# State-space layer: chunk states scanned in a turning frame, Toeplitz blocks placed by DMA, scratch moves in quarters

**Profile.** How to read it: one execution, slowest core, us unless ns; L and a number is a source line. 1 busy time by engine, 2 the same in 40 slices (tenths; PEclk the granted TensorE clock), 3 DMA queues, 4 the chain that set the end, 5 groups by cost and what they waited for, 6 DMA issues and landing times.

```text
span 2593.7 us, 29959 instructions
## 1 busy us (share of the span) xinstructions
PE 2371.0 (91%) x10874; PEld 1848.8 (71%) x10874; DVE 928.0 (36%) x1278; ACT 802.0 (31%) x1222; POOL 1046.5 (40%) x516
## 2 busy tenths in 40 slices
PE   6878888999998999989628899999999999999999
PEld 4648766878876888766517678888777546788887
DVE  4747524322214262117470223334125443333300
ACT  3231236222224223222200432222237444322211
POOL 3400045454534646532621435555334101455543
PEclk8978999999999999999756899999999788999999
DMA  2300021233222323224203223333222101233332
GB/s 92 107 17 1 1 68 33 89 94 97 93 81 90 97 89 97 90 84 87 41 0 58 66 86 97 97 97 100 89 83 70 33 1 33 83 96 97 103 101 88
DMA packets 68791, 189.59 MB, mean 73 GB/s; under 512 B 23152, under 2 KB 26096, under 8 KB 68208
## 3 DMA queue, kind: packets, MB, share of 16 engines
q1 hardware_dynamic: 58208, 182.62, 23.4%
q10 hardware_dynamic: 10512, 6.02, 1.0%
HBM read 182.32 MB, written 6.29 MB: 73 GB/s over the span
## 4 chain that ended last, share of the span: by engine, by line
PE 68%; issue 8%; DVE 4%; POOL 4%; ACT 2%; DMA 0%; ACTq 0%; POOLq 0%; DVEq 0%
PE ps L539 55%; POOL w_lo L1056 3%; PE ps L1015 1%; PE ps L913 1%; PE ps L908 1%; PE ps L1024 1%; PE ps L998 1%; PE ps L1003 1%; PE ps L583 1%; PE ps L751 1%; PE ps L774 1%; PE ps L944 1%; PE ps L978 0%; PE ps L888 0%; ACT w_hi L1227 0%
## 5 line engine op out<-in xcount | busy, mean ns | idle before, releaser
L1056 POOL TENSOR_TENSOR w_lo<-w_raw,w_hi 128x1024 fp32r<-128x1024 f32 (+2 forms) x299 | 767.0, 2566 | 1084.4 <-ACT w_hi L1227 1084.4
L539 PE MATMUL ps<-h_hi,w_hi 128*128 128x512 f32 x1536 | 614.9, 400 | 50.8 <-POOL w_lo L1056 21.9
L1227 ACT ACTIVATE w_hi<-w_raw 128x1024 fp32r<-128x1024 f32 (+2 forms) x299 | 329.7, 1103 | 925.4 <-PE ps L539 879.5
L539 PE MATMUL ps<-h_lo,w_hi 128*128 128x512 f32 x1536 | 603.8, 393 | 0.0
L539 PE MATMUL ps<-h_hi,w_lo 128*128 128x512 f32 x1536 | 603.2, 393 | 0.0
L539 PEld LDWEIGHTS ps<-h_hi,w_hi 128*128 128x128 f32 x1536 | 291.7, 190 | 135.0 <-issue 41.8
L539 PEld LDWEIGHTS ps<-h_lo,w_hi 128*128 128x128 f32 x1536 | 292.1, 190 | 62.5 <-issue 3.7
L539 PEld LDWEIGHTS ps<-h_hi,w_lo 128*128 128x128 f32 x1536 | 291.9, 190 | 62.0
L539 PE MATMUL ps<-e_hi,w_hi 128*128 128x512 f32 x352 | 140.6, 399 | 1.6 <-POOL w_lo L1056 1.6
L539 PE MATMUL ps<-e_hi,w_lo 128*128 128x512 f32 x352 | 140.4, 399 | 0.0
L539 PE MATMUL ps<-e_lo,w_hi 128*128 128x512 f32 x352 | 138.8, 394 | 0.0
(11 more groups left out here) (418 smaller groups left out, 3543.8 us busy)
## 6 DMA issues: line engine op xcount, KB each, us to landing
w_raw<-in_w SPq DMA_DIRECT2D x267, 512.0 KB, 3.6
w_raw<-in_w SPq DMA_DIRECT2D x32, 704.0 KB, 4.2
w_raw<-in_w SPq DMA_DIRECT2D x12, 768.0 KB, 4.3
x<-in_x SPq DMA_DIRECT2D x4, 512.0 KB, 5.6
scratch_u<-u_t SPq DMA_DIRECT2D x8, 256.0 KB, 4.7
u_b<-scratch_u SPq DMA_DIRECT2D x16, 128.0 KB, 6.4
scratch_y<-u_b ACTq DMA_DIRECT2D x32, 64.0 KB, 2.3
y_t<-scratch_y ACTq DMA_DIRECT2D x4, 512.0 KB, 3.6
```

The lines of the kernel that those rows point to most:

```text
L539: mm = pe.matmul(out, w[:, slot, w0 + k, 0:m], o[:, k0 + k, :], start=first and k == 0 and n == 0, stop=last and k == k_n - 1 and n == 2)
L1056: pool.tensor_tensor(w_lo[:, slot, 0:k_n, :], w_raw[:, slot, 0:k_n, :], w_hi[:, slot, 0:k_n, :], ALU.subtract).then_inc(lo_done, 1)
L1227: act.activation(w_hi[:, slot, 0:k_n, :], w_raw[:, slot, 0:k_n, :], ACT.Copy).then_inc(hi_done, 1)
```

**Timings so far.**

| what | value |
|---|---|
| time, median of 3 | 2599.68 us |
| profiled execution, its time and span | 2595.47 us, 2593.7 us |
| busy over the span: PE, DVE, ACT, POOL | 91%, 36%, 31%, 40% |
| chain that ended last | PE 68%, issue 8%, DVE 4%, POOL 4% |
| PE busy in 1150 to 1200 us, granted clock | 41.23 of 50 us, 0.93 |
| PE busy in 1225 to 1250 us, granted clock, DMA share | 8.01 of 25 us, 0.64, 0.72 |
| PE busy in 1300 to 1350 us, granted clock | 2.39 of 50 us, 0.50 |
| PE busy in 1350 to 1375 us, granted clock | 25.00 of 25 us, 0.63 |
| PE busy in 1455 to 1475 us, granted clock | 18.58 of 20 us, 1.00 |

**Computes.**

```python
def s5_mixer(h, w_in, lam_re, lam_im, log_step, b_re, b_im, c_re, c_im, d_skip, w_glu):
    u = (h @ w_in).reshape(bsz, seq, 64, 16)               # 64 groups of 16 channels
    step = exp(log_step)[:, None]
    a = exp(lam_re * step) * (cos, sin)(lam_im * step)     # 64 complex states a group
    br, bi = cmul(f_re, f_im, b_re, b_im)                  # f from a and lambda
    def scan_sequence(u_seq):
        bu = einsum('gnk,lgk->lgn', b, u_seq)              # complex
        x = associative_scan(x_l = a * x_{l-1} + bu_l)     # over the 512 tokens
        return einsum('gkn,lgn->lgk', cr, xr) - einsum('gkn,lgn->lgk', ci, xi)
    y = scan_sequence(u) + d_skip * u
    z = gelu(y.reshape(bsz, seq, 1024))
    val, gate = split(z @ w_glu, 2)
    return val * sigmoid(gate)
```

**Change tried.**

- The states are scanned in a frame that turns with the phase of the factor: tables `turn` (made on VectorE by repeated squaring and doubling) turn each chunk state back, two `tensor_tensor_scan` instructions a block run the real recurrence along the chunks, and the same tables turn the result forward. This is done for each of the four blocks; the layouts of `xp` and of the tables have the chunk innermost.
- The Toeplitz blocks are put together by 32 DMAs from `k_lag` into a zeroed `toep`. `k_lag` is made for all groups at once in PSUM, with `d_skip` added on its diagonal, so the separate product with `u` is gone.
- `u` goes through the scratch in four quarters, and the loads and stores of the outputs are issued by the sync queue.
- The power blocks for the inputs are made during the projection (three on VectorE, the fourth on GpSimd); those for the outputs have a buffer each.
- The first two units of `glu` weights are loaded and split during the passage. Output copies from PSUM and the GELU are on ScalarE; VectorE makes the low parts.

```diff
+            def s5_moves():
+                by_token = lambda t, r: t.rearrange("(g k) j c -> j k g c", k=GCH)[r]
+                for b in range(NB):
+                    if b == NB - 1:
+                        for u in (U0["glu"], U0["glu"] + 1):
+                            sp.wait_ge(lo_done, u + 1)
+                            sp.dma_start(w_raw[:, u % 2, 0:8, :].rearrange("p k n -> p (k n)"), t_w[u][:, 0:8 * P])\
+                              .then_inc(raw_in[u % 2], 16)
+                    for k in (2 * b, 2 * b + 1):
+                        sp.wait_ge(acc_free, T0["ssm_in"] + k + 1 + CREDIT)
+                        sp.dma_start(t_scratch_u[k * P:(k + 1) * P].rearrange("d j c -> d (j c)"), u_t[:, k, :])\
+                          .then_inc(u_out, 16)
+                    sp.wait_ge(u_out, 32 * (b + 1))
+                    gs = slice(2 * QB * b, 2 * QB * b + 2 * QB)
+                    for r in range(SUB):
+                        sp.dma_start(u_b[GCH * r:GCH * r + GCH, gs, :], by_token(t_scratch_u, SUB - 1 - r)[:, gs])\
+                          .then_inc(u_in[b], 16)
+                sp.wait_ge(kl_copied, 2)
+                for b in range(NB):
+                    sp.wait_ge(toep_zero, b + 1)
+                    for r in range(SUB):
+                        rows, ks = GCH * (r + 1), slice(GCH * r, GCH * r + GCH)
+                        sp.dma_start(toep[P - rows:P, b, ks, :], k_lag[0:rows, b]).then_inc(toep_in[b], 16)
+                for b in range(NB):
+                    sp.wait_ge(y_copied, 2 * b + 2)
+                    gs = slice(2 * QB * b, 2 * QB * b + 2 * QB)
+                    for r in range(SUB):
+                        sp.dma_start(by_token(t_scratch_y, r)[:, gs], u_b[GCH * r:GCH * r + GCH, gs, :]).then_inc(y_out, 16)
+                    sp.wait_ge(y_out, 16 * SUB * (b + 1))
+                    sp.dma_start(y_t[:, 2 * b:2 * b + 2, :],
+                                 t_scratch_y.rearrange("(t p) j c -> p t (j c)", p=P)[:, 2 * b:2 * b + 2])\
+                      .then_inc(y_in[b], 16)
...
+                def lags():
+                    pe.wait_ge(bp_done[1], 1)
+                    pe.wait_ge(lin_done, 12)
+                    pe.wait_ge(skip_done, 1)
+                    for q in range(NQ):
+                        for comp in range(2):
+                            for gp in range(2):
+                                rows = slice(64 * gp, 64 * gp + 64)
+                                pe.matmul(ps[:, 4 + gp, GCH * q:GCH * q + GCH], b_pow[rows, q // QB, q % QB, comp, :],
+                                          par_b(2 + comp)[rows, q, :], start=q == 0 and comp == 0, stop=False,
+                                          skip_group_check=True)
+                    for gp in range(2):
+                        for n, part in enumerate((rs, skip1)):
+                            mm = pe.matmul(ps[0:GCH, 4 + gp, 256 * n:256 * n + 256], fold[:, :],
+                                           part[:, :].rearrange("p (x g k) -> p g x k", g=2, k=GCH)[:, gp],
+                                           start=False, stop=True, skip_group_check=True)
+                        mm.then_inc(kl_done, 1)
+
+                def outputs(b):
...
+                turned(0)
+                inputs(0)
+                turned(1)
+                inputs(1)
+                turned(2)
+                lags()
+                inputs(2)
+                turned(3)
+                inputs(3)
+                for b in range(NB):
+                    outputs(b)
...
+                def decay(b):
+                    if b >= 2:
+                        act.wait_ge(scan_done, b - 1)
+                    act.activation(decays[:, b % 2, :, 1:NSUB],
+                                   decay8[:, QB * b:QB * b + QB].unsqueeze(2).to_broadcast([P, QB, NSUB - 1]),
+                                   ACT.Copy).then_inc(decay_set, 1)
+
+                def zeros(b):
+                    if b == NB - 1:
+                        act.wait_ge(lt_done, 4 * NB)
+                    act.activation(toep[:, b, 0:(SUB - 1) * GCH, :].rearrange("p r n -> p (r n)"),
+                                   decays[:, 0, 0, 0:1].to_broadcast([P, (SUB - 1) * 256]), ACT.Copy).then_inc(toep_zero, 1)
+
+                def outputs(b):
+                    for n in range(2):
+                        act.wait_ge(y_done, 2 * b + n + 1)
+                        act.activation(u_b[:, 16 * b + n:16 * b + 16:2, :],
+                                       ps[:, 2 + 2 * (b % 2) + n, :].rearrange("p (q c) -> p q c", q=QB), ACT.Copy)\
+                           .then_inc(y_copied, 1)
+
+                def activated(b):
+                    act.wait_ge(y_in[b], 16)
+                    for k in (2 * b, 2 * b + 1):
+                        v = V0["z"] + k
+                        act.wait_ge(val_lo, v + 1)
+                        link(act.activation(z_val[:, v % 2, :].rearrange("p (c j) -> p j c", j=SUB),
+                                            y_t[:, k, :].rearrange("p (j c) -> p j c", j=SUB), ACT.Gelu_apprx_tanh))
+                        act.activation(z_hi[:, k, :], z_val[:, v % 2, :], ACT.Copy).then_inc(val_hi, 1)
+
+                inputs(0)
+                act.wait_ge(decay_zero, 1)
+                decay(0)
+                next_unit("glu")
+                inputs(1)
+                decay(1)
+                inputs(2)
+                for gp in range(2):
+                    act.wait_ge(kl_done, gp + 1)
+                    act.activation(k_lag[:, :, :, gp:2 * QB:2],
+                                   ps[:, 4 + gp, :].rearrange("p (b q k) -> p b k q", b=NB, k=GCH), ACT.Copy)                       .then_inc(kl_copied, 1)
+                zeros(0)
+                zeros(1)
+                decay(2)
+                inputs(3)
+                zeros(2)
+                zeros(3)
+                decay(3)
+                outputs(0)
+                outputs(1)
+                for b in range(NB):
+                    act.wait_ge(toep_in[b], 16 * SUB)
+                activated(0)
+                outputs(2)
+                activated(1)
+                outputs(3)
+                activated(2)
+                activated(3)
...
+            def s5_turns():
+
+                dve.wait_ge(prep_act, 3)
+                tt(decay8[:, :], f(1), f(1), ALU.mult)
+                for _ in range(2):
+                    tt(decay8[:, :], decay8[:, :], decay8[:, :], ALU.mult)
+                unit_square(f(7), f(8), f(4), f(3))
+                unit_square(f(9), f(10), f(7), f(8))
+                unit_square(base8[:, 0, 0, :], base8[:, 0, 1, :], f(9), f(10))
+
+            def s5_bases():
+
+                for n in range(1, 6):
+                    unit_square(base8[:, n, 0, :], base8[:, n, 1, :], base8[:, n - 1, 0, :], base8[:, n - 1, 1, :])
...
+            def turn_level(n, t1, t2):
+
+                w = 1 << n
+                table = [turn[:, :, c] for c in range(2)]
+                new, old = slice(w, 2 * w), slice(0, w)
+                by = [base8[:, n, c, :].rearrange("p (b q) -> p b q", b=NB).unsqueeze(3).to_broadcast([P, NB, QB, w])
+                      for c in range(2)]
+                t1, t2 = (t.rearrange("p (b q c) -> p b q c", b=NB, q=QB) for t in (t1, t2))
+                cmul(*(t[:, :, :, new] for t in table), *(t[:, :, :, old] for t in table), *by, t1, t2)
+
+            def scan(b):
+
+                t, v = sq[:, :, :], stage[:, :, :]
+                turns2 = [turn[:, b, c].rearrange("p q c -> p (q c)").unsqueeze(1).to_broadcast([P, 2, SEQ]) for c in range(2)]
+                if b:
+                    dve.wait_ge(scan_done, b)
+                dve.wait_ge(xi_done, b + 1)
+                xi = ps[:, 6 - 6 * (b % 2):8 - 6 * (b % 2), :]
+                dve.tensor_tensor(v, xi, turns2[0], ALU.mult)
+                dve.tensor_tensor(t, xi, turns2[1], ALU.mult).then_inc(xi_read, 1)
+                dve.wait_ge(xi_read, b + 1)
+                dve.tensor_tensor(v[:, 0, :], v[:, 0, :], t[:, 1, :], ALU.add)
+                link(dve.tensor_tensor(v[:, 1, :], v[:, 1, :], t[:, 0, :], ALU.subtract))
+                dve.wait_ge(decay_set, b + 1)
+                r = decays[:, b % 2].rearrange("p q c -> p (q c)")
+                for c in range(2):
+                    ins = dve.tensor_tensor_scan(t[:, c, :], r, v[:, c, :], 0.0, ALU.mult, ALU.add)
+                link(ins)
+                seen = sq[:, :, :].rearrange("p m (q c) -> p m q c", q=QB)[:, :, :, 0:NSUB - 1]
+                back = stage[:, :, :].rearrange("p m (q c) -> p m q c", q=QB)[:, :, :, 0:NSUB - 1]
+                out = xp[:, QB * b:QB * b + QB, :, 1:NSUB].rearrange("p q m c -> p m q c")
+                turns4 = [turn[:, b, c, :, 0:NSUB - 1].unsqueeze(1).to_broadcast([P, 2, QB, NSUB - 1]) for c in range(2)]
+                dve.tensor_tensor(out, seen, turns4[0], ALU.mult)
+                link(dve.tensor_tensor(back, seen, turns4[1], ALU.mult))
```

(143 more changed lines are left out.)

252 lines of the change are left out of this document (84 added, 168 removed), and 2 rows, old and new, of tables (bp_done, cb_done).

**Effect.** Faster: a run takes 2.3% less time than it did.

The changed kernel takes 2542.43 us (median of 4 runs, 2533.69 to 2545.63) where the kernel before took 2601.72 us beside it. The ratio is 0.9772, with a 95% interval of 0.9756 to 0.9789: 59 us faster. The profiled executions differ by 49.9 us (2595.47 and 2545.54): that of the kernel before was 6.3 us quicker than its median, that of the changed kernel 3.1 us slower.

What follows compares the result with a forecast made beforehand. Bound by one serial passage from the last state-space input projection to the first gated-linear-unit matmul; its steps start the linear unit 85 us earlier, cut to 80 for queued DMA moves: 2520 us, range 2488 to 2556.

Steps and rivals of the forecast that it cites:

- the serial scan: Separate recurrence on VectorE between chunk states and outputs: said to hold the path 65.7 us, and to be removed.
- 5 off for queued DMA moves: Allowance for DMA moves of short packets queued behind one another: gain lowered from 85 us to 80 us.
- The work put ahead of the first eviction: VectorE's turning tables and power blocks (10 to 12 us each) delay last eviction and lag matrices about 20 us; eviction near 1243.
- The lag products: After the last eviction of the projection: lag matrices ready near 1266, their blocks in place near 1285.
- The outputs: The 384 output matmuls stay, keep the granted clock of 0.63, and take 56 us, to about 1341.
- The block scans: Four scans of ten VectorE operations, 10 us each, two or three hidden; from 1250 to about 1293.
- The term for the scratch and the GELU behind the outputs: Between the outputs and the linear unit: 16 us, so the linear unit starts near 1357 instead of 1442.
- The Toeplitz copies by DMA: Copies that place the lag matrices' blocks: to run before the first output block, in place near 1285.
- The feared other side: Quarter moves and extra work delay the projection, Toeplitz copies queue behind: eats all 85 us, about 2610 us; slower had 0.04.

Runs made afterwards that it cites:

- Fillers: Changed kernel with 8 unused matmuls of 128 by 256 ahead of the second and of the third output block: 2553.08 us, ratio 0.9821.

**Why the prediction was right, and where its sum was wrong.**

The forecast was 2520 us with a range of 2488 to 2556; measured were 2542.4, 59 us less than before, inside the range and on the side forecast, but with only three quarters of the 80 us of gain.

**The main cause: the serial scan left TensorE's path.** In the kernel before, the recurrence over the chunks stood alone between the chunk states and the outputs. With it left out, that kernel was 60.7 us faster, against 59.3 us for the whole change. In the changed kernel four block scans lie beside the input blocks, the lag products and the first outputs. Making the first output block wait for all four put 31 us back. The forecast had this mechanism right and its price nearly so (65.7 us by the chain of waits).

I measure by the passage from ScalarE's last operation on `rs`, ahead of the projection, to the last input tile of the linear unit's first matmul. The forecast sum had it about 85 us shorter and took 5 off for queued DMA moves; it became 52.5 us shorter, 257.0 to 204.5. The rest of the 59 us lies outside it and is not placed: the two profiled executions differ by 49.9 us, the medians by 59.3. Against the forecast's own steps the passage came out 31.9 us late: 12.8 up to the last eviction of `u`, 9.7 from there to the first output block, 10.6 in the output blocks, less 1.3 behind them. The misses in the sum did not cancel each other, and it was in part luck that the total came no further off: the 5 us taken off were meant for DMA moves that in the end held nothing, and 6.8 us of the measured gain are the part not placed. All four terms below were mis-sized on the same side:

- **The work put ahead of the first eviction.** The forecast let tables and power blocks together delay the last eviction by about 20 us, and its sum then set that eviction at 1243 us, only 14.4 us later than it had been. Counted from the start of the passage, the last eviction of `u` ends 71.4 us in, where before it ended 44.2 us in: 27.2 us. The larger part is the tables: 30 operations on VectorE between 1192.60 and 1212.67 us, 20.1 us, for which TensorE stood 17.5 us. Four small ones of them took 8.9 us beside GpSimd, and 0.2 us each is what their like took otherwise. Without these levels the kernel took 2526.7 us, 15.7 less. The three power blocks on VectorE took 11.3 us each, inside the 10 to 12 forecast.
- **The lag products.** The forecast had the lag matrices ready 23 us after the last eviction (1243 to 1266); they were copied out of PSUM 42.7 us after it (at 1305.7). The forecast named no price for the products themselves. They now stand in one piece of 24.1 us, with 3.5 us for the diagonal behind it, where they had been spread over the four input blocks with 17.7 us in all. The diff makes 128 matmuls of 16 columns on 64 rows out of 64 of 32 columns on 128 rows, but at the same clock a new one takes about half as long as an old one. What grew is the time at the low clock: three of the four old groups ran at a granted clock of 1.00, the new piece only in its first 3.7 us. Leaving half of the products out took 12.3 us off. TensorE also waited 6.4 us for ScalarE's first copy for the input blocks, which began only at 1263.07, after a piece of the linear unit's weights that the sync queue fetched late (1257.82); that order wasn't tried alone.
- **The outputs.** 56 us were forecast; the four blocks took 66.6, at a granted clock of 0.50 (1.2 GHz) but for the first (0.60). No measured time led to the 56: the four blocks of the kernel before took 59.2 us, two of them at 0.7 behind shift matmuls and two at 0.50. With the shift matmuls went 7 of the 12 us that their removal and that of one gap had freed. Fillers of the same size brought some of it back (14.8 and 15.0 us a block, from 16.8) and cost 12.2 us themselves, so the kernel became 10.7 us slower by the medians, and the passage 6.7 us longer: taking the shift matmuls out was still right. The blocks behind a filler stay above the 12.6 and 13.0 us of the kernel before because the weight loads of the Toeplitz tiles take 291 to 313 ns in the new layout even at full clock, where they took 186 to 192; the layout was not changed by itself.
- **The block scans.** 10 us each were forecast; the first two took 24 to 25 us, the third 18.8 and only the last 9.7. Beside GpSimd's products a `tensor_tensor_scan` of 512 took 2.9 us, and 1.2 us without. This miss cost little: with GpSimd's products for the outputs taken out the passage was 1.9 us shorter, and the kernel took 2535.7 us, 6.8 less with intervals that overlap. TensorE was the later one; with half of the lag products gone the output blocks wait 3.2 us for the scans.

The term for the scratch and the GELU behind the outputs held: 16 us forecast, 14.7 measured (22.3 before). The Toeplitz copies by DMA held too: TensorE goes from the last input block into the first output block at 1314.70 without a wait. What they need did cost something: ScalarE's filling of the Toeplitz tiles with zeros stands in the chain of waits for 3.3 us, ahead of its copies for the last input block, for which TensorE waited 2.4 us.

The feared other side, the projection held back by the extra work and the copies queued behind the moves, came in part: the projection did stand for 17.5 us. The copies did not hold anything.

On the scans, the Trainium skill's page SBUF — State Buffer, section "Who interferes with whom", says that a VectorE instruction with two SBUF inputs contends with a GpSimd instruction that reads SBUF, and one with at most one SBUF input, outside the 2-port modes, does not. By that rule the products from PSUM should be untouched and the rest slowed, and the trace agrees: 1.23 and 1.22 us against 2.44 and 2.83 us for half the elements, side by side in one scan.

On the outputs, the Trainium skill's page TensorE: Matmul & The Clock Gate, section "What's actually happening", says that this gate has been seen to pass half of the clock or all of it, and nothing between. The trace agrees: the block behind a filler, 0.70 over its whole length, has 0.97 in its first 6.4 us and 0.50 in the other 8.4.

**What to carry to other kernels.**

When a serial step is cut in blocks and laid beside another engine, price what must be made first for it, here tables on the engine that also evicts the projection, at the place where it will run: ahead of the first eviction 17.5 of the tables' 20.1 us held TensorE up. And don't take over a duration of small matmuls from a stage whose neighbours change, as the clock at which it was measured may go with them: here both the lag products and the output blocks had run partly at 1.00 and then ran mostly at 0.50.

**What was unexpected of the hardware.**

- TensorE stayed at a granted clock of 0.50 through 50 us of output blocks without a gap, fp32 matmuls of 64 columns with a weight load each (1331 to 1381 us). After 6 us of 256-column matmuls the same blocks began at 0.97 and fell to 0.50 again within the block.
- At full clock a weight load of a 128x128 fp32 tile took 186 to 192 ns where its columns lay side by side in SBUF, and 291 to 313 ns where they lay 16 elements apart; at 0.50 the two were nearly equal. That the layout is the reason follows from the source, not from a run of its own.
- VectorE operations of 32 and 64 elements a row took 2.0 to 2.4 us beside GpSimd's operations on two SBUF tiles, and 0.21 to 0.23 us otherwise: GpSimd's instructions there last 2.0 to 2.4 us, so the small operation seems to wait for a whole one.
